# The output projection makes its tiles in another order, with its weights loaded to match

**Profiler page.** One profiled execution on the slowest core, in us unless ns is written; L12 is line 12 of the kernel. 1 busy time (PEld: TensorE's weight loads), 2 busy tenths in 40 slices (PEclk: granted clock), 3 DMA queues, 4 the chain that ended last, 5 costly groups with the idle time before them and its releaser, 6 DMA issues.

```text
span 1440.4 us, 25402 instructions
## 1 busy us (share of the span) xinstructions
PE 1347.2 (94%) x9448; PEld 1238.5 (86%) x9448; DVE 942.7 (65%) x1526; ACT 585.2 (41%) x953; POOL 865.2 (60%) x460
## 2 busy tenths in 40 slices
PE   6998979987999999999999989789699999999998
PEld 6885656887999999999998756669699999999997
DVE  3456577388677666666736585764967777777775
ACT  4235457334333333333342354663443333333331
POOL 3645147365777777777655443364567777777771
PEclk9999999998999999999999999999899999999999
DMA  7110010030223333222421000111223222222221
GB/s 225 59 37 11 5 59 30 31 88 30 89 89 92 96 96 93 89 87 87 129 87 51 26 5 10 51 60 31 58 86 91 88 87 87 87 87 87 87 87 66
DMA packets 130257, 102.35 MB, mean 71 GB/s; under 512 B 8844, under 2 KB 116816, under 8 KB 130192
## 3 DMA queue, kind: packets, MB, share of 16 engines
q1 hardware_dynamic: 127528, 100.46, 22.8%
q10 hardware_dynamic: 2664, 1.02, 0.3%
HBM read 98.10 MB, written 3.36 MB: 70 GB/s over the span
## 4 chain that ended last, share of the span: by engine, by line
PE 76%; DVE 14%; ACT 3%; POOL 2%; issue 2%; DMA 1%; SPq 0%; ACTq 0%; DVEq 0%; POOLq 0%
PE ps L2201 33%; PE ps L1909 7%; PE ps L1913 7%; PE ps L1910 7%; PE ps L1892 3%; PE ps L1893 3%; PE ps L1894 3%; PE ps L1854 3%; PE ps L2142 3%; PE ps L2122 2%; POOL rs L746 2%; DVE hs_lo L1299 1%; PE ps L2006 1%; DVE tm L1451 1%; PE ps L2099 1%
## 5 line engine op out<-in xcount | busy, mean ns | idle before, releaser
L746 POOL TENSOR_TENSOR rs<-ms,mhalf 128x8 f32<-128x8 f32 (+5 forms) x66 | 140.5, 2132 | 218.9 <-DVE ms L1429 82.4
L845 POOL TENSOR_TENSOR w_lo<-raw,w_hi 128x1024 fp32r<-128x1024 f32 x132 | 228.4, 1757 | 50.7 <-ACT w_hi L1250 39.6
L1682 DVE TENSOR_REDUCE raw<-raw 128x512 f32<-128x1024 f32 x184 | 231.2, 1258 | 1.7 <-DMA raw<-in_w_gate 1.4
L845 POOL TENSOR_TENSOR w_lo_a<-raw,w_hi_a 128x512 fp32r<-128x512 f32 x88 | 178.5, 2040 | 75.3 <-ACT w_hi_a L1250 70.2
L1909 PE MATMUL ps<-act_hi,w_hi 128*128 128x288 f32 x704 | 195.8, 293 | 3.5 <-issue 3.5
L1910 PE MATMUL ps<-act_lo,w_hi 128*128 128x288 f32 x704 | 196.0, 294 | 0.0
L2201 PE MATMUL ps<-t_hi,w_hi 128*128 128x288 f32 x528 | 159.0, 301 | 25.3 <-DVE t_lo L1669 20.7
L1644 DVE TENSOR_TENSOR xT<-ps,xT 128x576 f32<-128x576 f32 x192 | 143.0, 755 | 58.8 <-PE ps L1913 58.7
L2201 PE MATMUL ps<-t_lo,w_hi 128*128 128x288 f32 x528 | 157.8, 299 | 0.0
L2201 PE MATMUL ps<-t_hi,w_lo 128*128 128x288 f32 x528 | 157.6, 298 | 0.0
L1913 PE MATMUL ps<-act_hi,w_lo 128*128 128x288 f32 x704 | 150.4, 295 | 0.0
(11 more groups left out here) (243 smaller groups left out, 3483.8 us busy)
## 6 DMA issues: line engine op xcount, KB each, us to landing
raw<-in_w_gate SPq DMA_DIRECT2D x88, 256.0 KB, 3.8
raw<-in_w_up SPq DMA_DIRECT2D x88, 256.0 KB, 3.8
raw<-in_w_down SPq DMA_DIRECT2D x20, 1024.0 KB, 4.8
raw<-in_w_in SPq DMA_DIRECT2D x10, 1024.0 KB, 5.3
raw<-in_w_o SPq DMA_DIRECT2D x8, 1024.0 KB, 5.1
x_tm<-in_x_prompt SPq DMA_DIRECT2D x4, 512.0 KB, 5.0
raw<-in_w_down SPq DMA_DIRECT2D x8, 256.0 KB, 3.4
out_y_prompt<-x_tm SPq DMA_DIRECT2D x8, 256.0 KB, 2.2
```

The lines of the kernel that those rows point to most:

```text
L746: pool.tensor_tensor(rs[:, c:c + n], ms[:, c:c + n], mhalf[:, 0:n], ALU.pow).then_inc(rs_ready, 1)
L845: pool.tensor_tensor(lo[:, k, cols], src, hi[:, k, cols].bitcast(F32), ALU.subtract).then_inc(lo_split, 1)
L1682: dve.tensor_reduce(raw[:, 2, j * Q:(j + 1) * Q], added(a, b), AX.X, ALU.add).then_inc(sums_added, 1)
```

**Starting point.**

| what | value |
|---|---|
| time, median of 3 runs | 1446.27 us (1446.21 to 1470.13) |
| the profiled execution | 1442.24 us, span 1440.4 us |
| TensorE busy (matmul) | 1347.2 us, 94% of the span |
| VectorE, GpSimd, ScalarE busy | 942.7, 865.2, 585.2 us |
| granted TensorE clock, mean | 0.984 of full speed |
| w_o transfers | 8 of 1 MB, 5.1 us from issue to landing (median) |
| the sixteen `x_sums` operations of layer 0 on VectorE | 23.7 us busy (6.3, 4.9, 6.0 and 6.5 by line) |

**Computes.**

```
x = x + merged @ p['w_o']                    # 1024 x 1024
h2 = rms_norm(x, p['g_ffn'])
x = x + (jax.nn.silu(h2 @ p['w_gate']) * (h2 @ p['w_up'])) @ p['w_down']
```

**Patch.** The tiles are made in the order 0, 4, 1, 5, 2, 6, 3, 7. A slot of `w_o` holds the weights of two neighbours in this order, which do not lie side by side in memory, and is loaded by two transfers of 512 KB, one for each tile. The adds, squares, `x_scale`, `x_sum`, `t_hi` and `t_lo` are placed anew in the lists of VectorE and ScalarE. On GpSimd the sums of squares are placed anew, and the last of them waits until all four `t_lo` are written.

```diff
+W_O_ORDER = [j + e * KT // 2 for j in range(KT // 2) for e in range(2)]
-        L["w_o"] = [slots.load() for _ in range(4)]
+        L["w_o"] = [slots.load(dmas=2) for _ in range(4)]
...
-        L["wo"] = [[ring.add("wo_added", with_last=h > 0) for h in range(2)] for _ in range(KT)]
+        L["wo"] = {m: [ring.add("wo_added", with_last=h > 0) for h in range(2)] for m in W_O_ORDER}
...
-                    load(n, by_k(n, COLS), a["w_o"][l][:, j * COLS:(j + 1) * COLS].rearrange("(k p) n -> p k n", p=P))
+                    load(n, *((by_k(n, COLS)[:, :, f * P:(f + 1) * P],
+                               a["w_o"][l][:, m * P:(m + 1) * P].rearrange("(k p) n -> p k n", p=P))
+                              for f, m in enumerate(W_O_ORDER[2 * j:2 * j + 2])))
...  # GpSimd
-                sum_squares(2 * l + 1, [4])
+                sum_squares(2 * l + 1, [4, 5])
                 for no in range(2, PIECES):
                     low_piece(gate_in, no)
-                sum_squares(2 * l + 1, [5])
                 low_piece(up_in, 0)
                 low_piece(up_in, 1)
-                sum_squares(2 * l + 1, [6, 7])
+                sum_squares(2 * l + 1, [6])
+                pool.wait_ge(t_lo_done, KT // 2 * (l + 1))
+                sum_squares(2 * l + 1, [7])
                 low_piece(up_in, 2)
...  # ScalarE
                 square_output(0)
+                x_scale(0)
                 square_output(1)
                 w_high(L["w_o"][2])
+                t_high(0)
                 square_output(2)
+                x_scale(1)
                 square_output(3)
-                x_scale(0)
-                x_scale(1)
                 w_high(L["w_o"][3])
+                t_high(1)
                 for no in range(2):
                     high_in(gate_in, no, None, 0)
                 square_output(4)
-                t_high(0)
+                x_scale(2)
+                square_output(5)
                 for no in range(2, PIECES):
                     high_in(gate_in, no, slots.last[L["w_o"][2]], SUMS * l)
-                square_output(5)
-                t_high(1)
-                x_scale(2)
+                t_high(2)
                 for no in range(2):
                     high_in(up_in, no, None, 0)
                 square_output(6)
                 x_scale(3)
-                t_high(2)
-                filled(act, L["wo"][-1][1])
+                filled(act, L["wo"][W_O_ORDER[-1]][1])
...  # VectorE
-                for m in range(4):
-                    add(m)
+                for k in range(2):
+                    add(k)
+                    add(k + KT // 2)
+                    x_sum(k)
+                    x_low(k)
+                add(2)
                 for j in range(4):
                     sum_in(j, gate_in, None, 0)
-                add(4)
-                x_sum(0)
-                x_low(0)
-                add(5)
-                x_sum(1)
-                sum_in(0, up_in, gate_in, 1)
-                x_low(1)
-                sum_in(1, up_in, gate_in, 1)
                 add(6)
                 x_sum(2)
                 x_low(2)
+                add(3)
+                for j in range(2):
+                    sum_in(j, up_in, gate_in, 1)
                 add(7)
                 x_sum(3)
...  # TensorE
-                for m in range(1, KT):
-                    split_ready(L["w_o"][m // 2])
-                    for u in L["wo"][m]:
+                for no in range(1, KT):
+                    split_ready(L["w_o"][no // 2])
+                    for u in L["wo"][W_O_ORDER[no]]:
                         free(u)
-                    out_tile(m)
+                    out_tile(no)
```

More of the change, by code:

```diff
@@ L323, in build_plan @@
         L["mt"] = {k: ring.add("merged_out") for k in MERGED}
-        L["w_o"] = [slots.load() for _ in range(4)]
+        L["w_o"] = [slots.load(dmas=2) for _ in range(4)]
         if len(ring.units) % 2:
             ring.skip()
-        L["wo"] = [[ring.add("wo_added", with_last=h > 0) for h in range(2)] for _ in range(KT)]
+        L["wo"] = {m: [ring.add("wo_added", with_last=h > 0) for h in range(2)] for m in W_O_ORDER}
         for j, n in enumerate(L["w_o"]):
-            slots.used(n, L["wo"][2 * j + 1][1])
+            slots.used(n, L["wo"][W_O_ORDER[2 * j + 1]][1])
         def down_units(n, y=None):
@@ L628, in _, with load @@
         def _(sp):
-            def load(n, dst, src):
+            def load(n, *parts):
                 if n >= 2:
@@ L635, in load @@
                         sp.wait_ge(lo_split, slots.ready[n - 2])
-                sp.dma_start(dst, src).then_inc(raw_loaded[n % 2], 16)
+                for dst, src in parts:
+                    sp.dma_start(dst, src).then_inc(raw_loaded[n % 2], 16)
             def by_k(n, cols, count=KT):
@@ L665, in _ @@
                         sp.wait_ge(sums_added, SUMS * l)
-                    load(n, by_k(n, c1 - c0, (rows.stop - rows.start) // P), in_cols(l, rows, c0, c1))
+                    load(n, (by_k(n, c1 - c0, (rows.stop - rows.start) // P), in_cols(l, rows, c0, c1)))
                     if l == 0 and n == L["w_in"][1]:
@@ L677, in _ @@
                 n = L["wq"]
-                load(n, raw[:, n % 2, 0:2 * HEADS * QK].rearrange("p (m n) -> p m n", m=2),
-                     a["w_q_up"][l].rearrange("(m p) n -> p m n", p=P))
+                load(n, (raw[:, n % 2, 0:2 * HEADS * QK].rearrange("p (m n) -> p m n", m=2),
+                         a["w_q_up"][l].rearrange("(m p) n -> p m n", p=P)))
                 n = L["wkv"]
-                load(n, raw[:, n % 2, 0:2 * WIDTH], a["w_kv_up"][l])
+                load(n, (raw[:, n % 2, 0:2 * WIDTH], a["w_kv_up"][l]))
                 for j, n in enumerate(L["w_o"]):
-                    load(n, by_k(n, COLS), a["w_o"][l][:, j * COLS:(j + 1) * COLS].rearrange("(k p) n -> p k n", p=P))
+                    load(n, *((by_k(n, COLS)[:, :, f * P:(f + 1) * P],
+                               a["w_o"][l][:, m * P:(m + 1) * P].rearrange("(k p) n -> p k n", p=P))
+                              for f, m in enumerate(W_O_ORDER[2 * j:2 * j + 2])))
                 down_src = a["w_down"][l].rearrange("(g f p) n -> g p f n", p=P, f=2)
@@ L922, in high_part, with square @@
                                ).then_inc(hs_hi_done, 1)
[L924 to L927, removed]
+            def square(m, no, k):
+                if no >= 2:
+                    act.wait_ge(summed, m * KT + no - 1)
+                act.activation(gate[:, no % 2, :], xT[:, k, :], ACT.Square).then_inc(squared, 1)
             for l, L in enumerate(plan):
@@ L940, in _ @@
                     if l:
-                        square(2 * l, k)
+                        square(2 * l, k, k)
                 w_high(L["w_in"][1], KT * KV_KR)
@@ L944, in _ @@
                     for k in range(KT):
-                        square(0, k)
+                        square(0, k, k)
                 def prep_first(t):
@@ L1145, in t_high, with square_output @@
                     act.activation(t_hi[:, :, k, :], x_sums[:, k % 2, :, :], ACT.Copy).then_inc(t_hi_done, 1)
-                def square_output(k):
+                def square_output(no):
+                    k = W_O_ORDER[no]
                     emptied(act, L["wo"][k][0])
-                    square(2 * l + 1, k)
+                    square(2 * l + 1, no, k)
                 def x_scale(k):
@@ L2145, in _, with out_tile @@
                         ins.then_inc(full, 1)
-                def out_tile(m, ks=None):
-                    by_feature(L["wo"][m], slots.raw[L["w_o"][m // 2]] % 2, m % 2 * P, COLS, KT, hs_hi, hs_lo,
-                               order=MERGED[1:], ks=ks, ready=None if m else lambda k: emptied(pe, L["mt"][k]))
+                def out_tile(no, ks=None):
+                    by_feature(L["wo"][W_O_ORDER[no]], slots.raw[L["w_o"][no // 2]] % 2, no % 2 * P, COLS, KT, hs_hi, hs_lo,
+                               order=MERGED[1:], ks=ks, ready=None if no else lambda k: emptied(pe, L["mt"][k]))
                 pe.wait_ge(gm_normed, NT * (l + 1))
@@ L2160, in _ @@
                         split_ready(L["w_o"][0])
-                        for w in L["wo"][0]:
+                        for w in L["wo"][W_O_ORDER[0]]:
                             free(w)
```

**Predicted.** The prediction took TensorE's 23.3 us of waits for low halves as the most to win. VectorE's chain ending 8.5 us earlier in each layer gave 17 us in all, hence 1429 us, range 1424 to 1438.

**Outcome.** Faster: a run takes 1.1% less time than it did.

| | before | after |
|---|---|---|
| time, median of 12 runs each | 1448.55 us | 1429.14 us |
| ratio, with its 95% interval | | 0.9887 (0.9852 to 0.9923) |
| the profiled execution | 1442.24 us, span 1440.4 us | 1429.14 us, span 1427.3 us |
| TensorE busy (matmul) | 1347.2 us | 1347.4 us |
| VectorE, GpSimd, ScalarE busy | 942.7, 865.2, 585.2 us | 949.2, 869.3, 585.4 us |

What follows compares the result with a forecast made beforehand.

Steps and rivals of the forecast that it cites:

- the end of VectorE's chain: VectorE's work from 279.3 to 336.8 us in layer 0 would end near 328, 8.5 us earlier in each layer.
- The bound: TensorE's waits for low halves of sums and activations in the feed-forward part: 23.3 us, the most that could be won.
- 16.7 us of waits for tiles: VectorE's idle time from the second output-projection tile on, nearly all ahead of the fifth, to be filled by sums 0 and 1.
- round allowance of 5.4 us: VectorE's chain would end near 328, not 322.6: late fourth tile, GpSimd's long splits, last sum's work behind the last tile.
- From the chain's end to the gain: VectorE's 8.5 us earlier end counted as gain in each layer, 17 us in all, leaving about 3 us of waiting a layer.
- The postponed sum of squares costs nothing: On GpSimd it follows the last low half by 1.5 us, while TensorE still has products to make.
- The two transfers cost nothing: The two loads of each w_o slot land long before their use and add no time.
- The strongest way to slower: All sixteen sum operations at 2.53 us beside GpSimd: 40.5 us, not 23.7; time 1462 us; slower by over 2%: 0.03.

**Why the prediction was right, and where its sum was off.**

The prediction was 1429 us, 17 us less, in a range of 1424 to 1438; the median is 1429.14 us, and the ratio of 0.9887 is 16.4 us of 1448.55. The path was right. The sum that led along it had a slip, and the terms from the end of VectorE's chain to the gain were off. That the median falls on the forecast is luck: the prediction counted from 1446.27 us, the median of three executions of the kernel before, of which twelve give 1448.55, and where it reckoned 17 us the traces show 14.4.

**The main cause** is that VectorE now makes activation sums 0 and 1 while it used to sit waiting for tiles of the output projection (ScalarE's and GpSimd's lists were moved to match, which no run took apart). With the new tile order and loads but the sums left in their old places the kernel takes 1447.17 us, ratio 0.9995 to the kernel before, and TensorE still waits 19.7 us for the low halves of the sums. With the early sums but without the postponed sum of squares it takes 1430.54 us, and the stage from the first tile's add to the second feed-forward block is 5.28 us shorter in layer 1 (79.61 to 74.33). The postponement adds 1.91 us on top, to 72.42. With the postponement alone TensorE's wait of 8.23 us for the low half of the third sum stands, and the stage is 0.95 us shorter. The sums' operations did not become faster, 23.3 us in place of 23.7 in layer 0.

**The bound, right.** The prediction had TensorE's 23.3 us of waits for low halves as the most that could be won. 8.9 us of them are left.

**The end of VectorE's chain, right, by a sum with a slip.** The chain was to end 8.5 us earlier in each layer, by filling most of 16.7 us of waits for tiles. Counted from the first tile's add, it ended 8.96 us earlier in layer 0 (54.89 us in place of 63.85), and the waits for tiles fell to 6.7 us. But the prediction measured the chain from the second tile's add at 279.3 us, 57.5 us long, and took all 16.7 us off it, although 5.56 of them lie ahead of that add and cannot be filled. Without the slip the sum is 57.5 - 11.1 + 2.5 = 48.9 us (48.6 were measured) and ends at 328.2. The prediction's sum ended at 322.6, and a round allowance of 5.4 us for what it could not size brought it near 328; that this matched the slip is luck.

**From the chain's end to the gain, mis-sized.** The prediction took these 8.5 us for the gain, 17 us in all, with about 3 us of waiting left in a layer. The stage became 7.2 us shorter in each layer, 14.4 us in all, and 4.4 us of waiting stayed. In layer 1 TensorE began its product over the activations 8.96 us earlier, about as reckoned, and then took 1.77 us more than before (19.92 in place of 18.15) to reach the same place in the next block. That is the term that the prediction did not have, and the next two paragraphs say what it is made of. The difference of 16.4 us by the ratio has an interval of 11 to 21 us, so it does not tell 14.4 from 17; the traces do.

**The postponed sum of squares costs nothing: wrong.** The prediction held that it would fit in while TensorE still had products to make. It moved a collision instead of ending it. During the last sum GpSimd now holds still, and three of VectorE's four operations take 0.52 us. But the postponed add and the weight split behind it then run beside VectorE's last three low halves of the activations, which took 4.42 us; without the postponement the same three took 2.27. Taking the postponement out, with the early sums kept, made the way from the activations' product to the next block 1.03 us shorter in layer 1 (18.89 in place of 19.92); 0.6 us of this is TensorE's waiting for `side` and `gate`, VectorE's additions of the block's products (2.58 and 0.29 us in place of 2.28 and none). The postponement is still a net gain, as it brings that product forward by 2.94 us.

**TensorE's clock, left out of the sum.** Behind its standstill TensorE works at the lower of its two clocks, 1.2 GHz, for a while, in both kernels. Before, that fell on the products over the sums (granted clock 0.56 of full speed on average from 327.96 to 332.96 us, after a wait of 8.23 us); behind these products TensorE still waited 1.43 us for VectorE's low halves of the activations, so a faster clock there would only have made that wait longer. Now it falls on the product over the activations (0.67 from 325.19 to 330.19, after a wait of 4.20 us), behind which little waiting is left to hide it. The way from that product to the next block in layer 1, before, after and with the postponement alone (window, length, busy us and instructions of PE, its weight loads, DVE, ACT and POOL, then the granted clock, DMA share and GB/s):

```profile
1040.35:1058.50 18.15, 15.26 (x114) 14.70 (x114) 16.28 (x27) 9.04 (x14) 6.58 (x6) 1.00 0.17 54
1024.13:1044.05 19.92, 16.98 (x114) 16.14 (x114) 18.81 (x27) 9.09 (x14) 11.34 (x8) 0.91 0.14 48
1048.13:1066.45 18.32, 15.40 (x115) 14.64 (x114) 17.01 (x24) 7.58 (x12) 11.35 (x8) 1.00 0.16 52
```

TensorE's idle time on this way is the same before and after (2.89 and 2.94 us); its matmuls take 1.72 us longer. With the postponement alone the collision is the same (the three low halves take 4.41 us), but the slow clock falls ahead of this way, and it takes 1.60 us less than after the whole change. With the early sums and without the postponement it is the other way round: no collision, a granted clock of 0.90, and 18.89 us, 0.74 more than before although a wait of 0.60 us for the last low half of the sums is gone from it. So the clock costs some 1.3 to 1.6 us on this way and the collision some 0.8 to 1.0, against the 0.60 us of waiting that went; the same differences in layer 0 are 1.3 to 1.4 and 1.0 to 1.1.

**The two transfers cost nothing: right.** They landed in 4.9 us in place of 5.1, and the kernel with them and the new order alone is at a ratio of 0.9995 (0.995 to 1.0039).

**The strongest way to slower** was that all sixteen operations of the sums would take 2.53 us beside GpSimd's long splits, 40.5 us in all. They took 23.3 us in layer 0 (12.9, 5.3, 3.0 and 2.1 by line), after 23.7 before. One operation in each of the first two sums ran into a long split and took 4.87 us; eight of the other fourteen ran free at 0.51 to 0.52.

**What to carry to other kernels.**

When an engine stands still for values built from two tiles, look whether the order of the tiles, and not the speed of any engine, makes them late: an engine that idles between tiles and is late behind the last one can be given pairs as soon as they are complete, and the order has to come with the work moved into the gaps, as alone it brought nothing. Do not read the gain from the end of the feeding chain alone: follow the engine that waits to the same instruction of the next block, as 8.96 us won at the one place were 7.19 at the other. TensorE's slow clock behind a standstill cost nothing that showed while TensorE still had to wait behind it, and over 1 us a layer once the waiting was gone, so ask which work will stand behind the wait that is left. A wait that keeps two engines apart moves their collision, so find what the delayed operation runs beside next.

**What the runs showed of the hardware.**

In these rows VectorE's operations with two inputs in SBUF hold still while one of GpSimd's tensor operations runs, so that GpSimd's time sets theirs. The timeline after, layer 0, VectorE and GpSimd:

```profile
282.38 4.61 POOL L743 TENSOR_TENSOR w_lo<-raw,w_hi 128x2048 fp32r<-128x2048 f32 x1 [0.19 <-ACT w_hi L910]
282.43 4.87 DVE L1669 SCALAR_TENSOR_TENSOR x_sums<-xT,gT,x_sums 128x288 f32<-128x288 f32 x1
```

```profile
301.87 4.33 POOL L849 TENSOR_TENSOR w_lo_a<-raw,w_hi_a 128x512 fp32r<-128x512 f32 x2 [2.12 <-ACT w_hi_a L1173]
...
303.25 5.04 DVE L1688 TENSOR_REDUCE raw<-raw 128x512 f32<-128x1024 f32 x4
```

```profile
327.68 1.95 POOL L759 TENSOR_TENSOR sumsq<-sumsq,gate 128x576 f32<-128x576 f32 x1 [4.92 <-DVE t_lo L1675]
329.39 4.42 DVE L1305 SCALAR_TENSOR_TENSOR hs_lo<-xT,gT,hs_hi 128x576 fp32r<-128x576 f32 x3
329.58 2.89 POOL L849 TENSOR_TENSOR w_lo<-raw,w_hi 128x1024 fp32r<-128x1024 f32 x1
```

An operation that takes 0.52 us alone began 0.05 us behind a split of 4.61 us and ended 0.31 us behind its end, after 4.87 us. The reductions, with one input, took 1.26 us each, the first of them beside GpSimd's splits; one that began at 316.34 us in the kernel before, where GpSimd was idle, took 1.25. The three low halves beside the postponed add and the split took 4.42 us, and 2.27 without the postponement.

The Trainium skill, page "SBUF — State Buffer", section "SBUF: two separate sides", calls the port pair that the two engines share an exclusive lock, held for the whole instruction by whichever starts first, and counts VectorE's operations with two SBUF inputs among those concerned when GpSimd reads SBUF; its section "Who interferes with whom" exempts `tensor_reduce` on trn2. This case's traces agree with both: 4.87 us beside a split of 4.61, and 1.26 us beside the splits.
